# Projection of a hybrid decoder layer: how many columns the narrow tiles of the projection move through TensorE

## The edit

The eight tiles that only the own tokens need (`LAST3`) ran their matmuls over the last 140 columns of the last third (`NARROW`, columns 204 to 343). They now run them over the last 256 (`MOVED`, columns 88 to 343). What is evicted and used afterwards is still `NARROW`. The number of matmuls, the weights, the transfers and the instructions of VectorE and ScalarE stay as they were.

```diff
@@ -219,6 +219,7 @@
 
 ALL, LAST3 = (0, 1, 2), (2,)
 NARROW = slice(O0 - 2 - L0, C3)
+MOVED = slice(C3 - 256, C3)
@@ -297,7 +298,7 @@
                 def product(m, n, kk):
-                    cols = slice(0, C3) if PROJ[m][2] == ALL else NARROW
+                    cols = slice(0, C3) if PROJ[m][2] == ALL else MOVED
                     ps, j = B[3 * (m % 2) + n][:, cols], m % 2
                     for i, (a, b) in enumerate(((0, 0), (0, 1), (1, 0))):
                         mm = pe.matmul(ps, part[:, j, a, kk * P:(kk + 1) * P], third((H, L)[b][:, kk, :], n)[:, cols],
```

## The program it belongs to

```python
h = rmsnorm(x, lp['g_mix'])
proj = h @ lp['w_in']                     # 1024 -> 672 + 1792
p_mla, p_rw = proj[..., :MLA_PROJ], proj[..., MLA_PROJ:]
c_q = p_mla[..., :Q_LORA]                 # queries: the core's own tokens only
c_kv = p_mla[..., Q_LORA:Q_LORA + KV_LORA]
k_r = p_mla[..., Q_LORA + KV_LORA:]
...
o_rw, ... = rwkv7_group(p_rw, ...)        # r and the gate: own tokens only; k, v, decay, a: all tokens
```

## Baseline

| | us |
|---|---|
| median of 3 runs | 972.09 |
| lowest, highest | 971.5, 975.36 |
| span of the profiled execution, slowest core (core 0) | 966.9 |
| spans of the 8 cores | 937.6 to 966.9 |
| PE busy | 883.2 (91%) |
| DVE busy | 487.6 (50%) |
| ACT busy | 307.0 (32%) |
| L303 on PE, weights against h_high, x704 | 179.5 |
| L303 on PE, weights against h_low, x352 | 116.9 |

### One profiled run, no edit

One profiled execution on the slowest core, in us unless ns is written; L12 is line 12 of the kernel. 1 busy time (PEld: TensorE's weight loads), 2 busy tenths in 40 slices (PEclk: granted clock), 3 DMA queues, 4 the chain that ended last, 5 costly groups with the idle time before them and its releaser, 6 DMA issues. The chain is left out here.

```text
span 966.9 us, 21355 instructions; the slowest of 8 cores (937.6 to 966.9 us)
## 1 busy us (share of the span) xinstructions
PE 883.2 (91%) x8868; PEld 758.1 (78%) x8868; DVE 487.6 (50%) x1398; ACT 307.0 (32%) x758; POOL 49.7 (5%) x65
## 2 busy tenths in 40 slices
PE   4999999986869759998999999999999798999996
PEld 3799999953645437985878888788788797999996
DVE  4764755521424245686555565555555512366602
ACT  5611110112223118323343343434331312444401
POOL 0000000025320000000000000000000000000000
PEclk9989999778679959999999999999999998999998
DMA  8231111243110043353000000000000891788880
GB/s 262 78 96 44 45 44 44 87 115 103 49 39 1 1 127 87 111 152 121 2 3 2 3 2 2 3 2 2 2 2 6 248 379 37 254 281 275 282 275 26
DMA packets 34790, 89.32 MB, mean 92 GB/s; under 512 B 5716, under 2 KB 15732, under 8 KB 34504
## 3 DMA queue, kind: packets, MB, share of 16 engines
q1 hardware_dynamic: 33032, 83.51, 27.0%
q0 software_dynamic: 1664, 4.46, 1.6%
HBM read 84.76 MB, written 3.20 MB: 91 GB/s over the span
## 5 line engine op out<-in xcount | busy, mean ns | idle before, releaser
L303 PE MATMUL psum<-h_high,pj_part 128*128 128x344 f32 (+1 forms) x704 | 179.5, 338 | 17.6 <-DVE h_low L408 15.4
L303 PEld LDWEIGHTS psum<-h_high,pj_part 128*128 128x128 f32 x704 | 132.0, 208 | 22.9 <-issue 11.0
L303 PE MATMUL psum<-h_low,pj_part 128*128 128x344 f32 (+1 forms) x352 | 116.9, 332 | 0.0
L1516 ACT ACTIVATE rc_W<-psum 128x256 f32<-128x256 f32 (+1 forms) x162 | 58.6, 362 | 179.0 <-PE psum L1433 177.6
L1433 PE MATMUL psum<-rc_W 64*64 64x64 f32 x1296 | 97.3, 233 | 0.0
L1423 PE MATMUL psum<-rc_W,rc_Wbd 128*128 128x128 f32 x384 | 93.6, 326 | 0.3 <-ACT rc_Wbd L1521 0.3
L1433 PEld LDWEIGHTS psum<-rc_W 64*64 64x64 f32 x1296 | 63.5, 133 | 23.3
L303 PEld LDWEIGHTS psum<-h_low,pj_part 128*128 128x128 f32 x352 | 73.3, 208 | 0.6
L1423 PEld LDWEIGHTS psum<-rc_W,rc_Wbd 128*128 128x128 f32 x384 | 57.1, 188 | 13.1 <-issue 0.4
L2129 PE MATMUL psum<-h,weights_late 128*128 128x138 f32 x512 | 61.2, 280 | 0.0
L2129 PEld LDWEIGHTS psum<-h,weights_late 128*128 128x128 f32 x512 | 60.7, 189 | 0.0
(11 more groups left out here) (388 smaller groups left out, 1631.1 us busy)
## 6 DMA issues: line engine op xcount, KB each, us to landing
weights_late<-in_w_post SPq DMA_DIRECT2D x63, 512.0 KB, 4.9
weights_early<-in_w_post SPq DMA_DIRECT2D x27, 512.0 KB, 5.0
pj_slot<-in_w_in SPq DMA_DIRECT2D x20, 512.0 KB, 3.5
mk_slot<-in_w_mkv SPq DMA_DIRECT2D x16, 512.0 KB, 3.6
h_full<-in_x SPq DMA_DIRECT2D x2, 1376.0 KB, 17.7
mp_uq<-in_w_uq SPq DMA_DIRECT2D x1, 1536.0 KB
h_full<-in_x SPq DMA_DIRECT2D x2, 688.0 KB, 9.5
rot<-in_rot SPq DMA_DIRECT2D x1, 1032.0 KB
```

Of the source, the lines that this page charges most:

```text
L303: mm = pe.matmul(ps, part[:, j, a, kk * P:(kk + 1) * P], third((H, L)[b][:, kk, :], n)[:, cols], start=(kk == 0 and i == 0), stop=(kk == D ...
L1516: act.activation(W[:, pp, planes, :], ps[:, :, planes, :], ACT.Copy).then_inc(S["n_taken"], 1)
```

## Measured

Run time went down by 1.1%.

With 256 columns the median is 959.44 us (958.72 to 964.5) against 971.8 (970.33 to 975.36) for the kernel before: 12.4 us between the medians, a ratio of 0.989 with a 95% interval of 0.985 to 0.993. A second series gave 959.25 against 970.94, ratio 0.988 (0.984 to 0.992). Of some of these kernels single executions took 26 to 77 us longer, with a lower clock on one die, and every median here leaves them out; the profiled execution with 344 columns (989.0 us) is one of them, but in it the clock was 1.00 in the narrow tiles on all 8 cores.

What follows compares the result with a forecast made beforehand. It took TensorE to bound the projection, with the clock as the cost in narrow tiles. The terms 4.3 + 5.7 - 1.5 + 1 gave 9.5 us, some perhaps lost downstream: 963 us, range 956 to 970.

Steps and rivals of the forecast that it cites:

- The pace of the narrow matmuls: Projection's narrow tiles: at half clock 116 more columns hide under about 256 cycles (213 ns); at full clock 120 to 130 ns.
- Why the clock fell: Projection on TensorE: narrow tiles cost the clock; moving 256 columns, they keep the full clock of the wide tiles.
- its rival: TensorE's pauses for weights lower the clock, so it falls as before; only 1.5 us added, 973.5 us; no separate chance given.
- The query tiles, 4.3 us: Core 0 around the query tiles: gaps of 5.12 and 5.04 us become about 3.0 and 3.8, the one before loses 0.9.
- The last tiles, 5.7 us less 1.5 for wider matmuls: Projection's end: core 0's 122.4 us between rw evictions becomes core 1's 116.7, gaining 5.7; wider full-clock matmuls cost 1.5 us.
- A warmer start of the next stage, 1 us: Stage after the projection: starting it with a warmer clock may give 1 us.

## Looking back

### Why the prediction was right, and where it was mis-sized

**The main cause.** The kernel gained 12.4 us (971.8 to 959.4) because TensorE's granted clock stays at 1.00 in the tiles that only the core's own tokens need. With 140 columns moved it fell to 0.50 while TensorE was busy: core 0 issued 27 matmuls between 64 and 69 us, and with 256 columns 42. The projection's last eviction starts at 189.5 us on the mean of the 8 cores and not at 198.3. With only the three query tiles widened the kernel gained 4.4 us by the ratio, with only the five last tiles 6.2. When the projection is delayed by 64 more matmuls of 344 columns at full clock, whose results nobody reads, the time goes back to 969.6 us, against 970.9 before and 959.3 with the change.

**The pace of the narrow matmuls: right at full clock, untested at half clock.** The prediction read that at half clock a narrow matmul takes 213 ns with 140 columns, about 256 cycles, and that 116 more columns would hide under them. No run shows 256 columns at half clock, as with them the clock stayed at 1.00 in these tiles. For full clock it expected 120 to 130 ns. There the pace is 106 to 111 ns with 140 columns, about 120 with 256 (three take 0.36 us) and 157 with 344. With 2.46 times the columns (344 for 140) the pace rises by less than half. That the weight load sets the lower bound was only argued; no run isolates it.

**Why the clock fell: right.** The prediction put it down to the narrow tiles; its rival was that the clock falls because TensorE pauses for weights. With 256 columns the pauses are still there (three on core 1, up to 0.9 us) and the clock stays at 1.00. With 344 it stays too. With 200 columns TensorE paused about as long as with 140, and once more, and the clock stayed. The windows of core 0 from 56 to 69 us (us, busy time and number of matmuls, of weight loads, clock, DMA share, GB/s), with 140 columns:

```profile
56.00:64.00 8.00, 7.06 (x56) 6.91 (x55) 1.00 0.10 24
64.00:69.00 5.00, 5.00 (x27) 5.00 (x26) 0.52 0.67 197
```

with 200 columns:

```profile
56.00:64.00 8.00, 7.08 (x56) 6.91 (x54) 1.00 0.11 25
64.00:69.00 5.00, 4.78 (x42) 4.61 (x41) 1.00 0.61 203
```

TensorE stood still for 0.94 us with 140 columns and for 1.14 with 200, and only with 140 the clock fell. The Trainium skill, "TensorE: Matmul & The Clock Gate", Part 1, describes a gate in front of the array with two levels, 1.2 and 2.4 GHz, set by the recent activity of the array. The trace agrees on the levels: the windows show 0.50, 1.00 or a mixture of the two, and the pace of the 140-column matmuls is 213 ns at the one and 106 to 111 at the other.

**The query tiles, 4.3 us: right.** The first eviction of the `rw` tiles, which follow the query tiles, starts 4.5 us earlier on core 0 and 4.2 us on the mean of the cores (77.5 to 73.3). With the query tiles alone widened the kernel gained 4.6 us by the medians, 4.4 by the ratio.

**The last tiles, 5.7 us less 1.5 for wider matmuls: the step that was mis-sized.** The prediction took the core that had kept its clock with 140 columns (116.7 us from the first to the last rw eviction) as the limit, and added 1.5 us because 256 columns are slower than 140 at full clock. The 1.5 is not there: with 256 columns the same distance is 116.2 us on the mean of the 8 cores and 116.8 on that core itself, with 200 it is 115.9. On the six cores that had lost their clock there it fell from 122.1 to 116.2, 5.9 us. At full clock the last tiles wait for their weights: on core 1 with 256 columns one wait ends when VectorE, busy without a pause from 175.1 us on, has done its part of them, and for the other ScalarE had itself waited 4.1 us for the transfer. A matmul that takes longer only shortens such a wait. TensorE's wait for the weights on core 1 between 60 and 200 us (us in total, times, longest), with 140 columns:

```profile
PE psum L303 <- DVE pj_part L402: 3.6, 3, 1.4
```

with 256 columns:

```profile
PE psum L304 <- DVE pj_part L403: 2.6, 3, 0.9
```

With 344 columns the waits are gone and the distance grows to 119.0 us, so from there on columns do cost. The term should have been 5.7 and 0, which makes the sum 11.0 and not 9.5. The last tiles alone widened gained 6.2 us by the ratio.

**A warmer start of the next stage, 1 us: right in size.** From its first to its last start the first attention product took 15.8 us on the mean and now takes 14.9, 0.9 us less. The clock still falls during the barrier on some cores. With 64 more matmuls right up to the barrier the span was 13.4, 1.5 us less than with the change.

**What stays open.** The projection ends 8.8 us earlier on the mean of the cores. The two cores that had kept their clock at the end before (their last evictions at 194.6 and 194.7 us) are not the ones that set the time before; on the six others it ends 10.0 us earlier. At the last start of the first attention product the mean core is 9.8 us ahead (217.4 to 207.6). The measured 12.4 us (10.7 and 11.7 by the ratios) is 1 to 3 us more. In other runs the rest went the other way: with 200 columns that lead was 9.2 us and the gain 6.9 (7.6 by the ratio), and with the 64 added matmuls the lead was 3.4 us and the gain 1.4. Core 1, the slowest core after the change, ends its projection 4.1 us earlier than before (194.6 to 190.5), and yet its whole span grew from 954.5 to 957.2 us. The attention stages spread by several us from core to core and kernel to kernel, with the same instructions: from the first to the last start of its score matmuls pass 39, 45 or 50 to 54 us, by die and core, before and after alike. Nothing here explains that spread, and how much of these differences is of it is open.

### What to carry to other kernels

Read the granted clock window by window next to busy time: a stretch at 100% busy and clock 0.50 is a stretch at half speed, and the average clock of the kernel (0.939 on core 0) hides it. Where narrow matmuls are not limited by their columns, moving more columns of data that is there anyway can buy back the clock for little, while a whole third ended the projection 4.2 us later than 256 columns. What a longer matmul costs must be taken from what follows it: if TensorE then waits for weights, as in the last tiles here, it costs nothing.

### What the runs showed of the hardware

- A matmul of 128 by 128 fp32r weights with its weight load has a pace of 106 to 111 ns at clock 1.00 with 140 columns moved, about 112 with 200 (three start in 0.33 to 0.34 us), 118 to 120 with 256 and 157 with 344; at clock 0.50 it is 213 ns with 140.
- The same five last tiles with 140 columns kept clock 1.00 on two of eight cores before, and on none of eight when they came about 4 us earlier (query tiles alone widened), in one profiled execution of each. Whether a core loses its clock in such a stretch is not fixed by the stretch's instructions alone.
- With 256 columns a wait of 3.2 to 3.3 us at the barrier behind the projection left a clock of 0.66 to 1.00, by core, in the window from 192 to 200 us, although the clock had been 1.00 up to the last tile. With 64 more matmuls before the barrier (a distance of 1.3 us between the starts) the product behind it ran at full clock on all cores, 13.3 to 13.4 us from its first to its last start.
